# First projection block taken up chunk by chunk during the x load, separate constant waits, and stores of three tiles

## The diff under test

- TensorE waits only for `onesb` at its start, VectorE only for `nw`, ScalarE for no constant; the other constants are waited for at the instructions that read them. SP issues `nw`, x chunk 0, `onesb`, x chunks 1 and 2, then the others and `xs_all` in the order of before.
- At its start POOL issues one block of weights. The second is issued when VectorE has written chunk 9 of `hb`, the third after chunk 13.
- After each chunk's sum of squares TensorE multiplies this chunk for all nine tiles of block (0, 0) (`pe_first`); the nine half-bank results lie in banks 0 to 4, two to a bank. Block (0, 0) is left out of stage 1 on TensorE; ScalarE evicts it there from the half banks. The small results of stage 0 (`ssqs`, `rc`) go to bank 7.
- `kout` becomes three buffers of three tiles. One store of 384 KB follows each third tile; the last three are one store of two tiles and one of the sample rows. ScalarE waits for the store and the bf16 copies of the same buffer in the block before.
- `kout` now lies over more of the buffers used later by the sample attention (`prod`, `qb`), so the first users of those wait for all stores (`staged`).

```diff
+    def pe_first(e, kc):
+        if kc == 0:
+            for b in range(5):
+                PS.take(e, ("first", b), S["kout"].at(0, 0, min(2 * b + 1, 8)))
...
+        e.wait_ge(*S["d_w0"].at(0))
+        pe_hT(e, 0, kc)
+        for ti in range(9):
+            m, last = 128 if ti < 8 else 16, ti % 2 == 1 or ti == 8
+            ins = e.o.matmul(PS.f32("okv", 0, 0, ti)[0:m, ti % 2 * 256:ti % 2 * 256 + 256], lhsT=hb[0][:, kc, ti * 128:ti * 128 + m], rhs=wv[:, kc, :],
+                             start=kc == 0 and ti % 2 == 0, stop=kc == 15 and last)
...
@@ pe_norm_step
             if st[2]:
                 pe_ssq(e, n, st[2] - 1)
+                if n == 0:
+                    pe_first(e, st[2] - 1)
...
+            if n == 0:
+                pe_first(e, 15)
...
@@ act_front
-                if i >= 3:
-                    e.wait_ge(*S[f"d_ko{i % 3}"].at(i - 3))
...
+                if which or c:
+                    pw, pc = (which, c - 1) if c else (0, 3)
+                    e.wait_ge(*S[f"d_ko{q}"].at(pw, pc))
+                    e.wait_ge(*S["kbf"].at(pw, pc, min(3 * q + 2, 7)))
+                    if q == 2:
+                        e.wait_ge(*S["kvs"].at(pw, pc, 8))
...
@@ pool_front
+            if kind == "nx" and n == 0 and st[2] in (9, 13):
+                e.wait_ge(*S["hx"].at(0, st[2]))
+                pool_w(e, ("okv", 0, 0), (st[2] - 5) // 4)
...
@@ sp_front
+                if ti in (2, 5):
+                    e.wait_ge(*S["kout"].at(which, c, ti))
+                    e.o.dma_start(out=(k_o, v_o)[which][q * 384:(q + 1) * 384, cs].rearrange("(t p) n -> p t n", p=128), in_=kout[q][:]).then_inc(*S[f"d_ko{q}"].hit(which, c))
+                elif ti == 8:
+                    e.wait_ge(*S["kout"].at(which, c, 8))
+                    e.o.dma_start(out=(k_o, v_o)[which][768:1024, cs].rearrange("(t p) n -> p t n", p=128), in_=kout[2][:, 0:2, :]).then_inc(*S["d_ko2"].hit(which, c))
+                    e.o.dma_start(out=(ks_o, vs_o)[which][:, cs], in_=kout[2][0:16, 2, :]).then_inc(*S["d_ko2"].hit(which, c))
```

More of the change, by code:

```diff
@@ L465, in pe_ssq @@
         ins.then_inc(*S["full"].hit("ssq", n, kc))
+    def pe_first(e, kc):
+        if kc == 0:
+            for b in range(5):
+                PS.take(e, ("first", b), S["kout"].at(0, 0, min(2 * b + 1, 8)))
+                for ti in range(2 * b, min(2 * b + 2, 9)):
+                    PS.of[("okv", 0, 0, ti)] = PS.of[("first", b)]
+        wv = wblk[0][:, 0:4096].rearrange("p (kc n) -> p kc n", kc=16)
+        e.wait_ge(*S["d_w0"].at(0))
[4 more added lines that the diff above has]
+                             start=kc == 0 and ti % 2 == 0, stop=kc == 15 and last)
+            if kc == 15 and last:
+                ins.then_inc(*S["full"].hit("okv", 0, 0, ti))
+                if ti % 2:
+                    S["full"].also("okv", 0, 0, ti - 1)
+        S["full"].also("load", 0)
     def pe_norm_step(e, st):
@@ L477, in pe_norm_step @@
             if own:
-                ps = PS.take(e, ("ssqs", n), S["rln"].at(n, 2))
+                ps = PS.take(e, ("ssqs", n), S["rln"].at(n, 2), fixed=7)
                 e.wait_ge(*S["sqs"].at(n))
@@ L482, in pe_norm_step @@
                 ins.then_inc(*S["full"].hit("ssqs", n))
+            if n == 0:
+                pe_first(e, 15)
         else:
-            ps = PS.take(e, ("rc", n), S["rcol"].at(n))
+            ps = PS.take(e, ("rc", n), S["rcol"].at(n), fixed=None if n else 7)
             e.wait_ge(*S["rB"].at(n))
+            e.wait_ge(*S["d_consts"].at("all"))
             for ti in range(9 if own else 8):
@@ L534, in pe_front @@
                 which, c, ti = st[1:]
-                pe_tm(e, 0, ("okv", which, c), 256, ti * 128, 128 if ti < 8 else 16, ("okv", which, c, ti), S["kout"].at(which, c, ti))
+                if which or c:
+                    pe_tm(e, 0, ("okv", which, c), 256, ti * 128, 128 if ti < 8 else 16, ("okv", which, c, ti), S["kout"].at(which, c, ti))
             elif kind == "kt":
@@ L582, in pe_group_step @@
             e.wait_ge(*S["glr1"].at())
-            e.wait_ge(*S["d_consts"].at(6))
+            e.wait_ge(*S["d_consts"].at("all"))
             for i in range(4):
@@ L855, in tensor_program @@
         e = Eng(o)
-        e.wait_ge(*S["d_consts"].at(7))
+        e.wait_ge(*S["d_ones"].at())
         pe_front(e)
@@ L1221, in dve_front @@
                     vst_free(e, i)
-                    e.o.tensor_copy(out=vst[i % 2][:, ti, :], in_=kout[(i * 9 + ti) % 3][:, :]).then_inc(*S["kbf"].hit(which, c, ti))
+                    e.o.tensor_copy(out=vst[i % 2][:, ti, :], in_=kout[ti // 3][:, ti % 3, :]).then_inc(*S["kbf"].hit(which, c, ti))
             elif kind == "kt":
@@ L1247, in dve_front, with staged @@
                 dve_group_step(e, n, n - 1, st)
+    def staged(e):
+        for q in range(3):
+            e.wait_ge(*S[f"d_ko{q}"].at(1, 3))
+        e.wait_ge(*S["kbf"].at(1, 3, 7))
+        e.wait_ge(*S["kvs"].at(1, 3, 8))
     def dve_self(e, part):
@@ L1254, in dve_self @@
                 e.wait_ge(*S["kvs"].at(0, c, 8))
+            staged(e)
             e.o.tensor_mul(out=prod[0:16, :], in0=qs_s[:], in1=ks_s[:]).then_inc(*S["sampd"].hit("t0"))
@@ L1524, in _build, with pool_w @@
     issued = [0]
-    def pool_w(e, load):
-        while issued[0] <= min(WINDEX[load] + 2, len(WPLAN) - 1):
+    def pool_w(e, load, ahead=2):
+        while issued[0] <= min(WINDEX[load] + ahead, len(WPLAN) - 1):
             i = issued[0]
@@ L1550, in pool_front @@
                 if st[1]:
-                    for c in range(8):
-                        e.wait_ge(*S[f"d_ko{(c * 9 + 8) % 3}"].at(c * 9 + 8))
+                    staged(e)
                     pool_keys(e, 0)
@@ L1760, in sp_front @@
                 which, c, ti = st[1:]
[L1761 to L1766, removed]
+                q, cs = ti // 3, slice(c * 256, (c + 1) * 256)
+                if ti in (2, 5):
[5 more added lines that the diff above has]
+                    e.o.dma_start(out=(ks_o, vs_o)[which][:, cs], in_=kout[2][0:16, 2, :]).then_inc(*S["d_ko2"].hit(which, c))
                     if which == 1:
@@ L1872, in sync_program @@
         e = Eng(o)
-        e.o.dma_start(out=nw[:], in_=nw_d).then_inc(*S["d_consts"].hit(0))
-        for i in range(3):
+        e.o.dma_start(out=nw[:], in_=nw_d).then_inc(*S["d_nw"].hit())
+        sp_x(e, 0)
+        e.o.dma_start(out=onesb[:], in_=onesb_d).then_inc(*S["d_ones"].hit())
+        for i in range(1, 3):
             sp_x(e, i)
[L1876 to L1880, removed]
+        for i, (dst, src) in enumerate(((identf, identf_d), (identb, identb_d), (Uf, U_d), (Ub, Ub_d))):
+            e.o.dma_start(out=dst[:], in_=src).then_inc(*S["d_consts"].hit(i))
+        e.o.dma_start(out=wgk[0:17, :], in_=wgk_d).then_inc(*S["d_consts"].hit(4))
+        e.o.dma_start(out=sbias[:], in_=sbias_d).then_inc(*S["d_consts"].hit("all"))
         e.o.dma_start(out=xs_all[:], in_=xsT.rearrange("(kc p) n -> p kc n", p=128)).then_inc(*S["d_xs"].hit())
```

24 lines of the change are left out of this document (11 added, 13 removed).

## What the kernel has to compute

```python
h = rmsnorm(x, attn_norm_w)
proj = h @ w_in                 # gq gk gv gg glr aq ak av, 2048 rows
...                             # gated linear attention on the first five
...                             # dilated window attention on aq, ak, av
x = x + concat(gla_part, att_part) @ w_out
x = x + square(relu(rmsnorm(x) @ w_up)) @ w_down
return rmsnorm(x), ak, av, ...  # ak and av of each token are outputs too
```

## Baseline

| | |
|---|---|
| median of three runs | 2503.13 us (2490.4 to 2528.58) |
| profiled execution, its own time | 2492.59 us |
| span of its slowest core (core 6) | 2491.1 us |
| TensorE busy on that core | 2285.0 us (92%) |
| ScalarE, VectorE, POOL busy | 602.8, 820.1, 398.3 us |
| chain that ended last | PE 82%, DMA 8% |

### One profiled run, no edit

The page is one execution under the profiler, slowest core; times in us unless marked ns, Lnnn a source line. Parts: engine busy times, 40 slices in busy tenths (PEclk is TensorE's granted clock), DMA queues, the critical chain, the costliest instruction groups (busy, mean ns, idle before and its releaser), DMA issues.

```text
span 2491.1 us, 44315 instructions; the slowest of 8 cores (2465.8 to 2491.1 us)
## 1 busy us (share of the span) xinstructions
PE 2285.0 (92%) x16764; PEld 1603.8 (64%) x16832; DVE 820.1 (33%) x1424; ACT 602.8 (24%) x1198; POOL 398.3 (16%) x525
## 2 busy tenths in 40 slices
PE   2989999999989999887488799999999999999997
PEld 0776577667767777665366556666666666666666
DVE  1122234344424432222133412242333323242336
ACT  2222034222222224454244312201011010101014
POOL 0000012222222211222244545000000000000000
PEclk9999999999999999888688799999999999999999
DMA  8577576899888963230734093825244251526213
GB/s 201 136 189 177 110 147 133 151 174 182 149 150 172 188 131 69 54 66 18 193 87 120 1 182 89 144 46 116 51 86 81 56 102 35 102 45 126 47 40 138
DMA packets 115427, 279.18 MB, mean 112 GB/s; under 512 B 12266, under 2 KB 61546, under 8 KB 104196
## 3 DMA queue, kind: packets, MB, share of 16 engines
q0 software_dynamic: 36800, 161.76, 37.4%
q1 hardware_dynamic: 78420, 114.57, 16.1%
HBM read 403.66 MB, written 34.38 MB: 176 GB/s over the span
## 4 chain that ended last, share of the span: by engine, by line
PE 82%; DMA 8%; ACT 2%; issue 2%; DVE 2%; SPq 1%; POOL 1%; DVEq 0%; ACTq 0%; another core or an unknown queue 0%; POOLq 0%
PE ps L816 18%; PE ps L840 18%; PE ps L522 16%; PE ps L510 15%; PE ps L783 3%; PE ps L714 2%; DMA xres_o<-xT 2%; DMA v_own<-kout_k 2%; PE ps L732 2%; PE ps L586 1%; DMA k_own<-kout_k 1%; PE ps L593 1%; PE ps L745 1%; DMA sbias_c<-sbias 1%; DMA xc_n<-xT 1%
## 5 line engine op out<-in xcount | busy, mean ns | idle before, releaser
L522 PE MATMUL ps<-wblk_n,hb_n 128*128 128x256 bf16 (+1 forms) x4288 | 500.5, 275 | 21.4 <-ACT kout_k L926 14.1
L522 PEld LDWEIGHTS ps<-wblk_n,hb_n 128*128 128x128 bf16 (+1 forms) x4288 | 417.9, 98 | 84.5 <-issue 25.6
L840 PE MATMUL ps<-HT_m,wd_m 128*128 128x348 bf16 (+3 forms) x3072 | 453.7, 310 | 0.3 <-ACT HT_m L1159 0.3
L816 PE MATMUL ps<-hb_n,wu_m 128*128 128x348 bf16 (+1 forms) x3072 | 452.7, 310 | 0.0
L510 PE MATMUL ps<-hb_n,wblk_n 128*128 128x512 bf16 (+5 forms) x2167 | 413.3, 349 | 2.6 <-issue 1.9
L816 PEld LDWEIGHTS ps<-hb_n,wu_m 128*128 128x128 bf16 x3072 | 300.2, 98 | 151.3 <-issue 0.2
L840 PEld LDWEIGHTS ps<-HT_m,wd_m 128*128 128x128 bf16 x3072 | 300.0, 98 | 151.6 <-issue 0.6
L510 PEld LDWEIGHTS ps<-hb_n,wblk_n 128*128 128x128 bf16 (+1 forms) x2192 | 213.4, 99 | 180.0 <-issue 10.3
L1159 ACT ACTIVATE HT_m<-rl_m 128x348 bf16<-128x348 f32 (+1 forms) x192 | 94.4, 492 | 751.4 <-DVE rl_m L1475 751.4
L1495 DVE TENSOR_TENSOR x1T_o<-x1T_o,ps 128x348 f32<-128x348 f32 (+3 forms) x384 | 196.1, 515 | 238.4 <-PE ps L840 238.4
L1475 DVE SCALAR_TENSOR_TENSOR rl_m<-ps,rB_n 128x348 f32<-128x348 f32 (+1 forms) x192 | 99.7, 519 | 353.7 <-PE ps L816 353.7
(11 more groups left out here) (189 smaller groups left out, 1871.9 us busy)
## 6 DMA issues: line engine op xcount, KB each, us to landing
wblk_n<-wflat POOLq DMA_DIRECT2D x52, 1024.0 KB, 11.9
xc_n<-xT SPq DMA_DIRECT2D x80, 512.0 KB, 7.4
wu_m<-wu_flat POOLq DMA_DIRECT2D x16, 2048.0 KB, 13.5
wd_m<-w_down POOLq DMA_DIRECT2D x16, 2048.0 KB, 25.3
Kt_s<-ck POOLq DMA_DIRECT2D x32, 256.0 KB, 9.7
Vt_s<-cv POOLq DMA_DIRECT2D x32, 256.0 KB, 9.3
xres_o<-xT SPq DMA_DIRECT2D x16, 512.0 KB, 6.1
y_own<-ytok_f SPq DMA_DIRECT2D x8, 1024.0 KB, 4.1
```

Source lines behind the costliest of these rows:

```text
L522: ins = e.o.matmul(ps[0:m, 0:ncols], lhsT=hb[n % 2][:, kc, t0:t0 + m], rhs=wv[:, kc, 0:ncols], start=kc == 0, stop=kc == 15)
L816: ins = e.o.matmul(ps[:, 0:n], lhsT=ub[:, kc, fc * 128:(fc + 1) * 128], rhs=hT[:, kc, c0:c0 + n], start=kc == 0, stop=kc == 15)
L840: ins = e.o.matmul(ps[:, 0:n], lhsT=wd[g % 2][:, fc, dc * 128:(dc + 1) * 128], rhs=HT[g % 2][:, fc, c0:c0 + n], start=f8 == 0, stop=f8 == 7)
```

## Timing with the edit

New time over old: 0.9875, so faster.

The changed kernel takes 2460.96 us (median of 4 runs) beside 2496.77 us before. The ratio is 0.9875 with a 95% interval of 0.9846 to 0.9904, a gain of 24 to 38 us. The forecast was 2458 us, "within 2%". The slowest core's span went from 2491.1 (core 6) to 2456.4 us (core 2), 34.7 us. Some runs were disturbed, with cores at a lower granted clock, and took up to 2823 us here; the medians hold them, all ratios leave them out.

The account below looks back on a forecast made before the run. TensorE work was 82% of the chain and the MLP full, so only the front could gain: 4.7 + 18.3 - 1.4 - 2.4 + 12.1 + 3.4 = 34.7 us off 2492.6 gave 2458 us, range 2441 to 2482.

Parts of the forecast that it names:

- Chunk 15: Stage 0: earlier constants and two later weight blocks bring the last x chunk at 57.0 us, gaining 4.7 us.
- Block (0, 0): Projection: multiplying this block chunk by chunk under the x load costs zero, gaining 18.3 us before what comes back.
- The bank wait: Start of block (0, 1): its first tile waits for ScalarE to empty bank 0, costing 1.4 us.
- Stores and clock: Projection stage: fewer store stalls gain 12.1 us, and the half-clock stretches that go with them 3.4 us.
- larger stores: Projection stage: 384 KB stores from three-tile buffers let waits reach back seven tiles, 12.2 us; gain 12.1 us.
- A lead is kept: From first query block to the end: front gains count in full, without growing as core 3's 11.1 us did.
- rival 3: Whole kernel: more than 50 us come, as the lead grows or a later weight wait goes; 2436 us, chance 0.13.
- the 3.8 us that come back: Start of block (0, 1): losses of 1.4 us for bank 0 and 2.4 us for slow first tiles at half clock.
- 1: Rival, projection stage: the stores still stall, so the gain is only 19 us; 2473 us, chance 0.12.
- 4: Rival, projection stage: large stores land so late that each block waits, slower than before; 2531 us, chance 0.04.
- 2: Rival, stage 0: chunk-wise matmuls run at half clock and become the bound, 8 us lost; 2466 us, chance 0.1.
- 5: Rival, whole kernel: the change does nothing to the time; 2490 us, chance 0.03.

Follow-up runs that it names:

- e4: Changed kernel with its three buffers of three tiles, but each tile stored by its own 128 KB DMA; ratio 0.9849.
- e5: Changed kernel with all three weight blocks issued at the start, as before the change; 2464.57 us.
- e2: Kernel before with only the three-tile `kout` buffers and their 384 KB stores added; ratio 0.9939.
- e6: Changed kernel with the second weight block issued at chunk 13 and the third after chunk 15; ratio 0.9875.
- e8: Changed kernel with each store of prompt-token keys and values issued a second time, into scratch; 2468.67 us.

## Afterwards

### Why the prediction was right or wrong

**Chunk 15: right direction, too small.** Forecast 57.0 us, measured 52.1 (51.2 to 53.7), below my lower bound of 53.9; the gain was 8.3 us, not 4.7. Two sizes in that term were off. The third block cost chunk 15 next to nothing on core 2, since it was issued at 50.2 us with chunk 15 nearly in, where I had put 3.15 us. And the chunks came faster than I took them: chunk 12 came at 40.9 us and chunk 3 at 24.0, 1.88 us each (1.98 in the mean of the cores) against 2.13. On e4's core 6, by contrast, chunk 15's load, issued ahead of the third block, landed together with it. The Trainium skill's page "DMA: Bandwidth & Descriptors" (Queues, rings and completion order) has a DMA engine take turns between its queues packet by packet, and that trace agrees with it. On core 2 of the changed kernel chunk 15 was there 2.6 us after the third block was issued, so there was little left to share.

**Block (0, 0): right, given the large buffers.** Forecast 18.3 - 1.4 - 2.4 = 14.5 us, measured 15.5 (e5 against e2). The forecast added this term to that of the stores as if the two were independent; with the old stores it would have been 8.7. The bank wait is 1.5 us, and the first tile of block (0, 1) takes 3.57 us. Missed: `rcol` comes sooner, since its 18 matmuls take 2.05 us instead of 3.68 on cores where TensorE is still at full clock.

**Stores and clock: right.** Forecast 12.1 + 3.4 us; by e2 the stores alone give 161.7 - 147.5 = 14.2 us between chunk 15 and the query block. From the start of block (0, 1) to the query block it was 134.4 us before (73.2 - 3.75 + 18.3 = 87.7 to 222.1) and 122.5 after (62.0 to 184.5), 11.9 us less, where the forecast with the moved slow tile was 13.1. The two terms, stalls and clock, were not told apart. The size of a 384 KB landing, which I took from `vscr` and `kscr` at 9.7 to 11.2 us, was mis-sized on the safe side: 6.4 and 8.2 us. And the step "larger stores" wasn't where the gain is: e4 shows the reach alone.

**A lead is kept: right.** Between the means of the table's ten kernels the span follows the start of the sample attention with a slope of 0.91 and a correlation of 0.97: a front that a change makes shorter shortens the span by about as much. Among the cores of one and the same execution the slope is 1.7 (95% interval 1.5 to 2.1, correlation 0.66, each kernel's mean taken off): a core that is ahead there gains more on the way to the end. That is what core 3 did, from 11.1 us at the query block to 25.3 at the end. So the prediction was right not to count the growth, and rival 3 took a lead that belongs to a core for one that a change makes. Why a core that is early is also quicker behind wasn't tested. The rest is 2191.5 us over all 80 cores with a standard deviation of 7.2. In the changed kernel the cores reach the sample attention within 2 us of each other and end 27 us apart. That is why core 7 gained 49.2 us and core 4 only 22.4, and why the slowest core's gain, 34.7 us, equals the sum of the forecast by luck: it compares two different cores, and the terms came to 37.6 in the mean, 8.3 for chunk 15 in place of 4.7, 15.5 for block (0, 0) in place of 14.5, and the remaining 13.8 for stores and clock in place of 15.5.

**Ranges and signs.** The bound of 44 us for the gain left out the 3.8 us that come back; the terms as stated reach 39.8 us, 2453 us. Four signs came ahead of their ranges: the first VectorE work at 8.9 us (12 foreseen), chunk 15 at 52.8 (54 to 60), block (0, 1) at 61.9 (63 to 69) and the query block at 185.0 us (188 to 196). The waits came as foreseen.

**Rivals.** 1 and 4 didn't come; e6 and e8 show their mechanism. 2 fell: nine matmuls took 2.2 us for the first two chunks and 1.24 from the third on. TensorE's windows on core 2 (columns as in the earlier trace rows):

```profile
26.30:37.00 10.70, 10.70 (x76) 6.58 (x73) 3.76 (x5) 6.00 (x6) 0.00 (x0) 1.00 0.95 280
50.10:53.20 3.10, 3.03 (x12) 1.50 (x13) 1.15 (x2) 1.41 (x2) 0.53 (x1) 0.50 0.99 379
61.90:65.50 3.60, 3.57 (x17) 2.56 (x18) 2.60 (x8) 3.19 (x8) 0.26 (x1) 0.50 0.86 220
```

From 26.3 to 37 us the batches of squares and nine matmuls followed each other without a gap, and the granted clock stayed at 1.00. After 5.95 us of waiting for chunk 13, at 50.2 us, the squares pair took 1.01 us again and the nine matmuls 2.23, with a granted clock of 0.50. The Trainium skill's page "TensorE: Matmul & The Clock Gate" (HAM oscillation) says of small batches with transfer waits between them that each starts at half clock; the trace agrees for this one wait, and the other batches had no such wait. 3 didn't come, and 5 is refuted by the ratio.

### What to carry to other kernels

A large wait at the start of an engine tells what came last, not what it costs: take the constants' wait away in thought and look for the next landing behind it. For output stores, count how many tiles back the wait for a buffer reaches and compare that time with the landing time; more buffers did here what larger DMAs could be credited with. A core's lead within one execution is no measure of what a change in the front will bring. Moving work under a transfer paid 15.5 of 18.3 us here, but only once the next stage could take it up, and bytes that are moved later have to fit beside what starts there, or they come back as a wait in the next stage.

### What the runs showed of the hardware

A store of 384 KB in rows of 1 KB landed after 6.4 to 8.2 us in the median where one of 128 KB had taken 4.4, not three times as long. With the engines full, such a store took 8.8 to 14.9 us in e8's medians and 18.9 us for e6's first two. A tile's 16 matmuls took 3.57 us at a granted clock of 0.50, against 1.75 at full clock. In the first stretch of both kernels the durations alone show half clock: the granted clock reads 1.00 there, while the first two batches of nine matmuls took 2.18 and 2.23 us in the changed kernel, and the 18 small matmuls of `rcol` took 3.68 us in the kernel before, against 2.05.
